# Mixture of experts on one core: rows of the experts added straight into a sum in DRAM, instead of stored and gathered back at the end

## The diff under test

The sum lives in DRAM. `sum_dram` takes the first residual in the router stage in place of `x1_dram`. A table entry now has two words, token and weight; unused slots point to 192 padding rows behind the tokens, in `h2_dram` and in `sum_dram`, which GpSimd clears at the start. In the loop VectorE multiplies the main rows, straight from PSUM, by weight and gate (`take_main`, in place of a copy on ScalarE) and the rest rows likewise, in one instruction more for each half; GpSimd adds 128 and 64 rows of block b - 1 into `sum_dram` with two accumulating indirect DMAs, between its chunks 9 and 10 of block b, and carries the ids of a block along in three small tiles. After the last block eight DMAs copy `sum_dram` to the output. In the router stage `now_i` has a place for each tile, so VectorE no longer waits for the placements of the tile before; GpSimd places two tiles behind instead of three; the last tile uses PSUM banks of its own.

```diff
-        x1_dram = nc.dram_tensor("x1_dram", [T, D], F32, kind="Internal").ap()
-        h2_dram = nc.dram_tensor("h2_dram", [T, D], F32, kind="Internal").ap()
-        slot_dram = nc.dram_tensor("slot_dram", [TABLE, 1], I32, kind="Internal").ap()
-        rows_dram = nc.dram_tensor("rows_dram", [SLOTS, D], F32, kind="Internal").ap()
+        h2_dram = nc.dram_tensor("h2_dram", [T + CAP, D], F32, kind="Internal").ap()
+        slot_dram = nc.dram_tensor("slot_dram", [TABLE, 2], I32, kind="Internal").ap()
...
-                sp.dma_start(x1_dram[bass.ds(t * P, P), :], x_res[s][:]).then_inc(c_stored[s], 16)
+                sp.dma_start(sum_dram[bass.ds(t * P, P), :], x_res[s][:]).then_inc(c_stored[s], 16)
...
+            n_blocks = sp.value_load(blocks[0:1, 0:1], min_val=NE, max_val=NE + MAXOV)
+            sp.wait_ge(rows_added, n_blocks * 32)
+            apart(sp)
+            for t in range(NT):
+                sp.dma_start(out[0][t * P:(t + 1) * P, :], sum_dram[t * P:(t + 1) * P, :]).then_inc(out_stored, 16)
+            sp.wait_ge(out_stored, 16 * (NT + NT))
...
+            nc.gpsimd.memset(blank[:], 0.0).then_inc(table_zero, 1)
+            pool.wait_ge(table_zero, 2)
+            nc.gpsimd.tensor_copy(zero_i[:, :, 0], cst("pad")).then_inc(table_zero, 1)
+            pool.wait_ge(table_zero, 3)
+            pool.dma_start(slot_dram.rearrange("(p n) a -> p (n a)", p=P),
+                           zero_i[:].rearrange("p n a -> p (n a)")).then_inc(table_cleared, 16)
+            pool.dma_start(sum_dram[T:, :].rearrange("(p n) d -> p n d", p=CH),
+                           blank[:].unsqueeze(1).broadcast_to([CH, CAP // CH, D])).then_inc(table_cleared, 16)
+            pool.dma_start(h2_dram[T:, :].rearrange("(p n) d -> p n d", p=CH),
+                           blank[:].unsqueeze(1).broadcast_to([CH, CAP // CH, D])).then_inc(table_cleared, 16)
+            pool.wait_ge(table_cleared, 16 * 3)
 
...
             def place(t):
 
                 pool.wait_ge(slots_now, t + 1)
-                apart(pool)
                 for k in range(TOPK):
-                    nc.gpsimd.indirect_dma_start(slot_dram, bass.IndirectOffsetOnAxis(now_i[:, k:k + 1], 0),
-                                                 now_token[:], None).then_inc(table_written, 16)
-
-            for t in range(3):
+                    nc.gpsimd.indirect_dma_start(slot_dram, bass.IndirectOffsetOnAxis(now_i[:, t, k:k + 1], 0),
+                                                 entry[:, t, k, :], None).then_inc(table_written, 16)
+
+            for t in range(2):
                 r2_pow(t)
-            with pool.Fori(3, NT) as t:
+            for t in range(2, NT):
                 r2_pow(t)
-                place(t - 3)
-            for t in range(NT - 3, NT):
+                place(t - 2)
+            for t in range(NT - 2, NT):
                 place(t)
-            pool.wait_ge(table_written, 16 + 16 * NT * TOPK)
+            pool.wait_ge(table_written, 16 * NT * TOPK)
 
             for s in range(2):
...
-                pool.dma_start(slot_ids[:, 0:1], slot_dram[bass.ds(b * CAP, P), :]).then_inc(ids_loaded, 16)
-                pool.dma_start(slot_ids[0:CAP2, 1:2], slot_dram[bass.ds(b * CAP + P, CAP2), :]).then_inc(ids_loaded, 16)
+                pool.dma_start(ids_next[:, 0, :], slot_dram[bass.ds(b * CAP, P), :]).then_inc(ids_loaded, 16)
+                for half in range(2):
+                    pool.dma_start(ids_next[half * CAP2:(half + 1) * CAP2, 1, :],
+                                   slot_dram[bass.ds(b * CAP + P, CAP2), :]).then_inc(ids_loaded, 16)
...
+            def ids_to_now(b):
+
+                pool.wait_ge(ids_loaded, b * 48 + 48)
+                apart(pool)
+                nc.gpsimd.tensor_copy(ids_now[:], ids_next[:]).then_inc(ids_moved, 1)
+
+            def ids_to_out(b):
+
+                pool.wait_ge(ids_moved, b * 2 + 1)
+                if not (isinstance(b, int) and b == 0):
+                    pool.wait_ge(rows_added, b * 32)
+                apart(pool)
+                nc.gpsimd.tensor_copy(ids_out[:], ids_now[:]).then_inc(ids_moved, 1)
+
+            def add_rows(b):
+
+                pool.wait_ge(ids_moved, b * 2 + 2)
+                pool.wait_ge(y_main, b * 2 + 2)
+                pool.wait_ge(y_rest, b * 2 + 2)
+                apart(pool)
+                nc.gpsimd.indirect_dma_start(sum_dram, bass.IndirectOffsetOnAxis(ids_out[:, 0, 0:1], 0), y_out[:], None,
+                                             compute_op=ALU.add).then_inc(rows_added, 16)
+                nc.gpsimd.indirect_dma_start(sum_dram, bass.IndirectOffsetOnAxis(ids_out[0:CAP2, 1, 0:1], 0),
+                                             fold_down[0:CAP2].rearrange("p a n -> p (a n)"), None,
+                                             compute_op=ALU.add).then_inc(rows_added, 16)
+
+            def next_rows(b):
+
+                pool.wait_ge(ids_moved, b * 2 + 1)
+                apart(pool)
                 load_ids(b + 1)
                 gather(b + 1)
-                for ci in POOL_CHUNKS:
-                    low_part(b, ci)
-
-
-            further = pool.value_load(blocks[0:1, 1:2], min_val=0, max_val=MAXOV)
-            pool.wait_ge(rows_stored, n_blocks * 32)
-            pool.wait_ge(xt_hi, n_blocks * 3 + 3)
-            pool.wait_ge(xt_lo, n_blocks * 3 + 3)
+
+            ids_to_now(0)
+            next_rows(0)
+            for ci in POOL_CHUNKS:
+                low_part(0, ci)
+
+            def block_of(b):
+                ids_to_out(b - 1)
+                pool.wait_ge(ids_moved, b * 2)
+                ids_to_now(b)
+                next_rows(b)
+                low_part(b, POOL_CHUNKS[0])
+                low_part(b, POOL_CHUNKS[1])
+                add_rows(b - 1)
+                low_part(b, POOL_CHUNKS[2])
+                low_part(b, POOL_CHUNKS[3])
+
+            block_of(1)
+            with pool.Fori(2, n_blocks) as b:
+                block_of(b)
+            last = pool.value_load(blocks[0:1, 2:3], min_val=NE - 1, max_val=NE + MAXOV - 1)
+            ids_to_out(last)
+            add_rows(last)
...
-                wait(act, y_rest, b * 2)
-                nc.scalar.copy(fold_down[0:CAP2, blk, :], (sa, s_b)[blk][CAP2:P, :]).then_inc(down_copied, 1)
+                wait(act, rows_added, b * 32)
+                act.wait_ge(ids_moved, b * 2 + 2)
+                nc.scalar.activation(fold_down[0:CAP2, blk, :], (sa, s_b)[blk][CAP2:P, :], ACT.Copy,
+                                     scale=ids_out[CAP2:P, 1, 1:2].bitcast(F32)).then_inc(down_copied, 1)
...
-            def take_y(b, blk):
-
-                act.wait_ge(chunk_done, b * NCH + BLOCK_END[4 + blk])
-                wait(act, rows_stored, b * 32)
-                nc.scalar.copy(y_out[:, blk * WCOLS:(blk + 1) * WCOLS], (pj1, pj2)[blk][:]).then_inc(y_main, 1)
...
-                dve.wait_ge(table_written, t * 16 * TOPK + 16)
-                apart(dve)
-                st(nc.vector.tensor_copy(now_token[:], cst("token")[:, bass.ds(t, 1)]), False)
-                nc.vector.tensor_copy(now_i[:], now_slot[:]).then_inc(slots_now, 1)
+                st(nc.vector.tensor_tensor(now_slot[:], now_slot[:], cst("unread")[:, bass.ds(t * TOPK, TOPK)], ALU.min))
+                nc.vector.tensor_copy(now_i[:, bass.ds(t, 1), :].rearrange("p a k -> p (a k)"),
+                                      now_slot[:]).then_inc(slots_now, 1)
...
-                wait(dve, rows_stored, b * 32)
-                nc.vector.tensor_tensor(rest_io[CAP2:P, blk * WCOLS:(blk + 1) * WCOLS], (sa, s_b)[blk][0:CAP2, :],
-                                        fold_down[0:CAP2, blk, :], ALU.add).then_inc(y_rest, 1)
+                dve.wait_ge(ids_moved, b * 2 + 2)
+                nc.vector.scalar_tensor_tensor(fold_down[0:CAP2, blk, :], (sa, s_b)[blk][0:CAP2, :],
+                                               ids_out[0:CAP2, 1, 1:2].bitcast(F32), fold_down[0:CAP2, blk, :],
+                                               ALU.mult, ALU.add).then_inc(rest_scaled, 1)
+                dve.wait_ge(rest_scaled, b * 2 + blk + 1)
+                nc.vector.tensor_tensor(fold_down[0:CAP2, blk, :], fold_down[0:CAP2, blk, :],
+                                        g2[0:CAP2, blk * WCOLS:(blk + 1) * WCOLS], ALU.mult).then_inc(y_rest, 1)
+
+            def take_main(b, blk):
+
+                dve.wait_ge(chunk_done, b * NCH + BLOCK_END[4 + blk])
+                wait(dve, rows_added, b * 32)
+                dve.wait_ge(ids_moved, b * 2 + 2)
+                cols = slice(blk * WCOLS, (blk + 1) * WCOLS)
+                nc.vector.scalar_tensor_tensor(y_out[:, cols], (pj1, pj2)[blk][:], ids_out[:, 0, 1:2].bitcast(F32),
+                                               g2[:, cols], ALU.mult, ALU.mult).then_inc(y_main, 1)
 
             def expert(b, before, after, more=True):
 
                 if before is not None:
+                    take_main(before, 0)
                     take_rest(before, 0)
```

(150 more changed lines are left out.)

22 lines of the change are left out of this document (2 added, 20 removed).

## The computation

```python
x = x + g1 * y                                   # the first residual
h = rms_norm(x, norm2_g[l]) * (1.0 + sc2) + sh2
logits = xt @ w_router + b_router                # xt: the 1024 rows of h
top_vals, top_idx = lax.top_k(logits, TOP_K)     # TOP_K = 4, N_EXPERTS = 32
top_w = jax.nn.softmax(top_vals, axis=-1)
...
g = jnp.minimum(xb @ w_gate[e] + b_gate[e], 7.0)
u = jnp.clip(xb @ w_up[e] + b_up[e], -7.0, 7.0)
yb = (g * jax.nn.sigmoid(1.702 * g) * (u + 1.0)) @ w_down[e] + b_down[e]
...
x = x + g2 * sum_over_4_experts(top_w * yb)      # the second residual
```

## Baseline

| | before |
|---|---|
| median of 3 runs | 2470.93 us (2467.8 to 2471.13) |
| profiled execution, its own time | 2471.23 us |
| its span | 2469.5 us |
| PE busy | 2191.2 us (89%) |
| DVE busy | 1578.3 us (64%) |
| ACT busy | 1203.9 us (49%) |
| POOL busy | 965.7 us (39%) |
| an indirect gather of 128 rows (L694), mean issue on POOL | 1.53 us |
| a store of 512 KB to `rows_dram`, issue to landing | 6.9 us |
| HBM read, written | 504.84 MB, 42.00 MB |

### Profiler output for the unedited kernel

The page is one execution under the profiler, slowest core; times in us unless marked ns, Lnnn a source line. Parts: engine busy times, 40 slices in busy tenths (PEclk is TensorE's granted clock), DMA queues, the critical chain, the costliest instruction groups (busy, mean ns, idle before and its releaser), DMA issues.

```text
span 2469.5 us, 31476 instructions
## 1 busy us (share of the span) xinstructions
PE 2191.2 (89%) x9872; PEld 1639.3 (66%) x9873; DVE 1578.3 (64%) x1876; ACT 1203.9 (49%) x1490; POOL 965.7 (39%) x419
## 2 busy tenths in 40 slices
PE   6599999997984999999999999999999999999950
PEld 2356666664543787788788877887778787877840
DVE  1056666655446565687688766875657685756866
ACT  0022222222012564587588745874557575755830
POOL 0311111100124443375376633662335463533754
PEclk9799999997995999999999999999999999999985
DMA  9201111113364586699799966996669796967948
GB/s 349 72 9 52 51 51 51 42 43 139 129 200 151 198 296 213 231 368 334 254 371 374 359 212 219 369 350 210 214 211 319 257 360 216 320 205 245 370 150 300
DMA packets 254056, 547.28 MB, mean 222 GB/s; under 512 B 17100, under 2 KB 17532, under 8 KB 252872
## 3 DMA queue, kind: packets, MB, share of 16 engines
q1 hardware_dynamic: 231656, 478.89, 55.7%
q0 software_dynamic: 15200, 42.83, 5.5%
q10 hardware_dynamic: 7168, 25.17, 2.6%
HBM read 504.84 MB, written 42.00 MB: 221 GB/s over the span
## 4 chain that ended last, share of the span: by engine, by line
PE 72%; DVE 14%; DMA 5%; issue 4%; POOL 2%; ACT 2%; SPq 0%; DVEq 0%; POOLq 0%; ACTq 0%
PE pj L2090 14%; PE pj L2092 13%; PE pj L2091 13%; PE pj L1727 6%; DVE w_lo L1530 5%; PE pj L2083 2%; DMA rows<-rows_dram,slot_main 2%; PE gb L2095 2%; PE gb L2096 2%; PE sa L2096 2%; PE sa L2095 2%; PE pj L1889 2%; DMA slot_dram<-now_token,now_i 1%; PE pj L1707 1%; PE pj L1734 1%
## 5 line engine op out<-in xcount | busy, mean ns | idle before, releaser
L702 POOL TENSOR_TENSOR w_lo<-raw,w_hi 128x2048 fp32r<-128x2048 f32 x128 | 643.7, 5040 | 593.3 <-ACT w_hi L940 593.3
L940 ACT CAST w_hi<-raw 128x2048 fp32r<-128x2048 f32 x384 | 720.6, 1911 | 1.5
L1530 DVE TENSOR_TENSOR w_lo<-raw,w_hi 128x2048 fp32r<-128x2048 f32 x256 | 632.8, 2522 | 3.6 <-ACT w_hi L940 1.8
L2090 PE MATMUL pj<-w_hi,xT 128*128 128x512 f32 x1024 | 406.2, 397 | 0.0
L2092 PE MATMUL pj<-w_lo,xT 128*128 128x512 f32 x1024 | 403.0, 394 | 0.0
L2091 PE MATMUL pj<-w_hi,xT 128*128 128x512 f32 x1024 | 402.5, 393 | 0.0
L2090 PEld LDWEIGHTS pj<-w_hi,xT 128*128 128x128 f32 x1024 | 194.8, 190 | 47.2 <-issue 6.2
L2092 PEld LDWEIGHTS pj<-w_lo,xT 128*128 128x128 f32 x1024 | 194.1, 190 | 41.2
L2091 PEld LDWEIGHTS pj<-w_hi,xT 128*128 128x128 f32 x1024 | 194.2, 190 | 39.9
L2090 PE MATMUL pj<-w_hi,actT 128*128 128x512 f32 x512 | 203.3, 397 | 14.4 <-DVE actT L1599 10.1
L1727 PE MATMUL pj<-w_in_sb,hT 128*128 128x512 f32 (+1 forms) x512 | 210.3, 563 | 0.9 <-DVE hT L1143 0.9
(11 more groups left out here) (332 smaller groups left out, 3554.4 us busy)
## 6 DMA issues: line engine op xcount, KB each, us to landing
raw<-in_w_gate SPq DMA_DIRECT2D x128, 1024.0 KB, 7.2
raw<-in_w_up SPq DMA_DIRECT2D x128, 1024.0 KB, 7.3
raw<-in_w_down SPq DMA_DIRECT2D x128, 1024.0 KB, 5.2
rows_dram<-y_out ACTq DMA_DIRECT2D x32, 512.0 KB, 6.9
ada_late<-in_w_ada SPq DMA_DIRECT2D x7, 2048.0 KB
ada<-in_w_ada SPq DMA_DIRECT2D x5, 2048.0 KB
w_in_sb<-in_w_in SPq DMA_DIRECT2D x1, 9280.0 KB, 29.0
rows_dram<-rest_io ACTq DMA_DIRECT2D x32, 256.0 KB, 7.2
```

The costliest lines, as they stand in the source:

```text
L702: nc.gpsimd.tensor_tensor(w_lo[ci][:], raw[ci][:], w_hi[ci % NHI][:].bitcast(F32), ALU.subtract).then_inc(lo_pool, 1)
L940: nc.scalar.copy(w_hi[ci % NHI][:], raw[ci][:]).then_inc(hi_ready, 1)
L1530: nc.vector.tensor_tensor(w_lo[ci][:], raw[ci][:], w_hi[ci % NHI][:].bitcast(F32), ALU.subtract).then_inc(lo_dve, 1)
L2090: nc.tensor.matmul(main[:], moved[:, k, 0, :], hi, start=False, stop=False)
```

## Expected

It took light blocks as full on TensorE (busy 36.5 of 37 us) and DMA (share 1.00). 2471 less 56 (end), less 24 (router stage), plus 29 (light blocks) gave 2420 us, range 2372 to 2470.

## On the chip

Slower: a run takes 2.0% more time than it did.

The changed kernel takes 2519.9 us, the kernel before 2469.72 us in the same runs: a ratio of 1.0204, 95% interval 1.0188 to 1.022. It is slower by 50 us where 51 us less was forecast, and outside the range.

The account below looks back on a forecast made before the run.

Parts of the forecast that it names:

- The end: From the last copy out of PSUM to the span's end: 90 us to about 34, a gain of 56.
- The router stage: VectorE no longer waits for the landing of placements: 4 us from each of 6 tiles, a gain of 24.
- VectorE was said to have room: Light blocks: four more VectorE instructions of 0.7 us, 2.8 us more against 3.7 us idle.
- GpSimd's two issues ahead of chunks 10 and 11: Light blocks: some 3 us of issue against 1.2 us of slack, so TensorE stalls 1 to 2 us.
- 5% more traffic on full DMA queues: Loop: accumulating writes also read 0.8 MB; part of the 1.5 us taken per light block, 29 us in all.
- Heavy blocks: Loop blocks with rest rows' products: no loss taken, as VectorE waits ahead of its chain there.
- The way to be slower that was named: Accumulating scatters fill DMA engines twice over: 5 us per light block, 1 per heavy, 107 in all; slower had 0.12.

## Looking back

### Why the prediction was wrong

The main cause: in light blocks VectorE waits for GpSimd. The change adds four instructions to VectorE in each block. Two of them, the gate multiplications of the rest rows, read two operands from SBUF, and so do its subtractions of weights. Such an instruction does not run beside a GpSimd subtraction, which also reads SBUF; whichever is later waits until the other has ended. In the kernel before, VectorE's chunks 6, 7 and 8 of a light block (one with at most 128 rows) had begun 4.7 us ahead of GpSimd's chunk 9 and were nearly through. In the changed kernel they begin 1.6 us ahead of it: chunk 7 takes 6.69 us instead of 2.28, and the gate multiplication of the rest rows 2.50 us instead of 0.68 under GpSimd's chunk 5. TensorE then stands still for 3.4 us until chunk 7 is ready and, in most light blocks, works the next 3.4 us at 1.2 GHz instead of 2.4. The 18 intervals of light blocks, from mark to mark (a ScalarE cast that runs once in each block), went from 705.4 to 816.2 us, the 13 of heavy blocks stayed at 851.6 and 851.4. With GpSimd's subtraction turned into a clearing of the same tile, which reads nothing, and all else kept, the light ones took 707.5 us and the kernel 2357.9 us. With all work kept, GpSimd's scatters put ahead of its chunk 9 and that chunk held back until VectorE had ended its three, the kernel took 2427.3 us against 2519.9.

The Trainium skill, in "SBUF — State Buffer", section "Who interferes with whom", says that a DVE instruction with two SBUF inputs contends with a GpSimd instruction that reads SBUF, and not with one that only writes it, and that the loser blocks for the whole instruction. Both halves agree with the traces: 6.69 us under a GpSimd subtraction, 2.3 us beside its clearing.

Point by point:

- The end, from the last copy out of PSUM on, was to shrink by 56 us, from 90 to 34. It shrank from 90.1 to 26.4 us (from 2489.9 to 2516.4), by 64. The way was right; the 34 us had the copy near the top of its 12 to 23 us, and it took 15.9. Counted from the last block's mark the gain is 58.2 us (134.0 to 75.8), since that stretch holds the last block, itself light and 5.4 us longer than before.
- The router stage was to gain 24 us, 4 in each of 6 tiles. It gained 5.5. The landing of the placements is indeed off the chain, and the last four tiles take about 17 us each where they took 18.5 to 20.4. But the changed kernel also clears 192 padding rows in two tensors, and GpSimd waits for that ahead of the first norm: 10.1 us of idle time in the trace. With that wait moved to GpSimd's first placement the first block began 7.7 us earlier. The sum had left this wait out. It had also made the gain too large: from the fourth norm to the last it is 10 us (77.6 to 67.7), 2.5 us in each of four tiles, and from there to the first block another 6.4 (37.1 to 30.7); by the fourth norm the kernel was 10.8 us behind.
- VectorE was said to have room: 2.8 us more work against 3.7 us idle in a light block. This is the step that failed. It took the durations of the other instructions as fixed and asked only how much time was free. The added work put other instructions under GpSimd's, and VectorE grew to 42 us busy in a block of 44. That work alone, put into the kernel before, made it 225 us slower (2695.7 us), with two chunks of each light block waiting instead of one.
- GpSimd's two issues ahead of chunks 10 and 11 were to stall TensorE by 1 to 2 us through lateness. They did not: of TensorE's waits of more than 0.25 us in the light intervals of the changed kernel, 36 with 69.9 us in all are for VectorE's subtractions and none is for a chunk of GpSimd. What the issues do is make GpSimd end late enough to collide: with VectorE's added work taken back and the scatters kept, six of 18 light blocks still took 45 to 46 us, as GpSimd's late chunk 11 met VectorE's first chunk of the next block, and the kernel took 2471.2 us instead of the 2410 expected of that run.
- 5% more traffic on full DMA queues was to cost. With plain scatters the light blocks summed to 816.4 us, against 816.2 with accumulating ones: none of their loss is the accumulation's.
- Heavy blocks were to be unchanged, and were. The reason given, that VectorE waits ahead of its chain, was half of it: each held one 4.4 us collision before and after, and holding GpSimd back until VectorE's three chunks were done took 38 us out of the 13.
- The way to be slower that was named, DMA engines filled twice, would have given 2498 us. The time, 2519.9 us, came out on that side, by another mechanism.

The sum as it should have stood: 2469.5 of span, less 5.5, plus 110.6, less 58.2, is 2516.4 us. What stays open is how the 110.6 us divide between the work added on VectorE and that added on GpSimd: taken alone they cost 213 us (on VectorE, in the kernel before) and 67 us (on GpSimd, with ScalarE scaling) from first to last block, so they don't add up, and it is the meeting of the two schedules that counts.

### What to carry to other kernels

An instruction whose duration varies between equal instances is waiting inside it: compare mean and minimum by group (2834 and 2274 ns for VectorE's subtraction here) before adding work to that engine, as idle time does not show that wait. Where VectorE and GpSimd both run long instructions that read SBUF, count how many start under the other's; a shift of 3 us in one of them can cost 4 us and more in each turn, and a wait that holds one back behind the other can be cheaper than letting them race (here 93 us). Look also for work that a change needs only to set itself up, and for the first wait behind it.

### What the runs showed of the hardware

- A GpSimd copy of 128 x 4 integers, 0.19 us alone, took 2.77 us when a VectorE subtraction with two SBUF inputs was under way.
- Issuing an accumulating indirect DMA of 128 rows of 4 KB took GpSimd 1.59 us with VectorE at rest and 3.48 us when it began under one of VectorE's subtractions; a plain one took 0.99 us and 2.86 us. The Trainium skill, in "SBUF — State Buffer", section "Who interferes with whom", has it that `tensor_tensor` did not stall DMA issue in its probe; for these indirect issues, whose indices lie in SBUF, the trace shows them longer by 1.9 us when begun under a `tensor_tensor`, and the measurement decides.
- A VectorE instruction with one of its two full operands in PSUM and the other in SBUF kept its 0.73 us beside a GpSimd subtraction.
- The copy of 4.2 MB from DRAM to DRAM took 15.9 us from first issue to the end of the span, at 256 GB/s.
